# Products with values placed behind the next pair's first transposes in two attentions

**Profile.** How to read it: one execution, slowest core, us unless ns; L and a number is a source line. 1 busy time by engine, 2 the same in 40 slices (tenths; PEclk the granted TensorE clock), 3 DMA queues, 4 the chain that set the end, 5 groups by cost and what they waited for, 6 DMA issues and landing times.

```text
span 1288.4 us, 20889 instructions
## 1 busy us (share of the span) xinstructions
PE 1251.0 (97%) x7936; PEld 1111.4 (86%) x7936; DVE 954.4 (74%) x1261; ACT 697.8 (54%) x1010; POOL 174.5 (14%) x177
## 2 busy tenths in 40 slices
PE   7999899999999999999999998999999999999998
PEld 6899788888978887888889998888888989788886
DVE  4897687776677768777656696999856877899943
ACT  5475555554446655555445334766544766566632
POOL 3011211017120002000010512000131401100000
PEclk8999899999999999999999999999999999999999
DMA  7534398755545345766555456976555634676541
GB/s 255 183 124 129 99 252 217 218 176 184 192 153 160 129 124 163 198 178 186 180 196 167 146 189 174 259 196 194 180 180 171 199 130 132 183 198 190 193 167 65
DMA packets 278101, 225.78 MB, mean 175 GB/s; under 512 B 8560, under 2 KB 264576, under 8 KB 277776
## 3 DMA queue, kind: packets, MB, share of 16 engines
q1 hardware_dynamic: 274768, 213.94, 54.8%
q0 software_dynamic: 2848, 10.58, 2.8%
q10 hardware_dynamic: 416, 0.31, 0.1%
HBM read 223.72 MB, written 2.64 MB: 176 GB/s over the span
## 4 chain that ended last, share of the span: by engine, by line
PE 88%; DVE 7%; ACT 2%; issue 1%; DMA 1%; POOL 1%; SPq 0%; POOLq 0%; ACTq 0%; DVEq 0%
PE ps L1658 31%; PE ps L1659 16%; PE ps L1649 8%; PE ps L1650 7%; PE ps L1651 7%; PE ps L1657 4%; DVE wlo L1053 3%; PE ps L1656 2%; DVE x L1083 2%; PE ps L1899 2%; PE ps L1866 1%; PE ps L1865 1%; PE ps L1864 1%; PE ps L1916 1%; ACT whi L708 1%; PE ps L1945 1%
## 5 line engine op out<-in xcount | busy, mean ns | idle before, releaser
L1053 DVE TENSOR_TENSOR wlo<-raw,whi 128x2048 fp32r<-128x2048 f32 (+1 forms) x204 | 465.8, 2284 | 127.2 <-ACT whi L708 127.1
L708 ACT CAST whi<-raw 128x2048 fp32r<-128x2048 f32 (+1 forms) x204 | 383.0, 1881 | 136.7 <-PE ps L1659 52.7
L1658 PE MATMUL ps<-x,whi 128*128 128x512 f32 x1232 | 445.3, 400 | 11.3 <-DVE x L1083 11.3
L1659 PE MATMUL ps<-x,wlo 128*128 128x256 f32 x1232 | 346.1, 281 | 0.0
L1658 PEld LDWEIGHTS ps<-x,whi 128*128 128x128 f32 x1232 | 232.5, 189 | 61.8 <-DVE x L1083 13.5
L1649 PE MATMUL ps<-x,whi 128*128 128x256 f32 x936 | 275.1, 294 | 9.3 <-DVE wlo L1053 2.5
L1650 PE MATMUL ps<-x,whi 128*128 128x256 f32 x936 | 265.9, 284 | 0.0
L1651 PE MATMUL ps<-x,wlo 128*128 128x256 f32 x936 | 265.7, 284 | 0.0
L1659 PEld LDWEIGHTS ps<-x,wlo 128*128 128x128 f32 x1232 | 233.5, 190 | 7.4
L1649 PEld LDWEIGHTS ps<-x,whi 128*128 128x128 f32 x936 | 179.7, 192 | 19.0 <-issue 7.5
L1650 PEld LDWEIGHTS ps<-x,whi 128*128 128x128 f32 x936 | 179.9, 192 | 0.3
(11 more groups left out here) (196 smaller groups left out, 1561.0 us busy)
## 6 DMA issues: line engine op xcount, KB each, us to landing
raw<-in_ffn_w_in SPq DMA_DIRECT2D x88, 512.0 KB, 5.0
raw<-in_ffn_w_gate SPq DMA_DIRECT2D x44, 512.0 KB, 4.0
raw<-in_ffn_w_up SPq DMA_DIRECT2D x44, 512.0 KB, 5.3
raw<-in_ffn_w_out SPq DMA_DIRECT2D x38, 512.0 KB, 4.3
raw<-in_ffn_w_down SPq DMA_DIRECT2D x32, 512.0 KB, 4.0
raw<-in_na_w_qkv SPq DMA_DIRECT2D x24, 512.0 KB, 4.5
raw<-in_od_w_in SPq DMA_DIRECT2D x24, 512.0 KB, 4.6
raw<-in_da_w_qkv SPq DMA_DIRECT2D x22, 512.0 KB, 5.5
```

The source lines that it names most:

```text
L708: nc.scalar.copy(whi[:, c % RING, 0:n], raw[:, c % RING, 0:n]).then_inc(w_hi, 1)
L1053: nc.vector.tensor_tensor(wlo[:, c % RING, 0:n], raw[:, c % RING, 0:n], whi[:, c % RING, 0:n].bitcast(F32), ALU.subtract).then_inc(w_lo, 1)
L1658: mm(dst, hi, x.rearrange("p a t -> p (a t)"), start=start, stop=False)
L1659: return mm(dst[:, 0:S], lo, x[:, 0, :], start=False, stop=False)
```

**Old kernel.**

| | before |
|---|---|
| time, median of 3 runs | 1289.58 us (1287.57 to 1292.93) |
| profiled execution, its time | 1290.17 us |
| profiled execution, its span | 1288.4 us |
| TensorE matmul busy | 1251.0 us (97%) |
| VectorE busy | 954.4 us (74%) |
| ScalarE busy | 697.8 us (54%) |
| chain that ended last, share of TensorE | 88% |
| granted TensorE clock, mean | 0.991 |

**Reference program.**

```python
# second attention (neighbourhood), per head
s = jnp.einsum('bhqd,bhkd->bhqk', qr, kb).astype(jnp.float32) + bias
s = jnp.where(key_mask, s, -jnp.inf)
a = jax.nn.softmax(s, axis=-1)
o = jnp.einsum('bhqk,bhkd->bhqd', a.astype(vb.dtype), vb)
...
h = h + o @ w_o
# third attention, forgetting heads (the others: a bias by distance, also causal)
logits = jnp.einsum('bhqd,bhkd->bhqk', q_i, k).astype(jnp.float32) * ATTN_SCALE
logits = logits + f_i[..., :, None] - fcum[..., None, :]
logits = jnp.where(kpos[None, :] <= qpos[:, None], logits, -jnp.inf)
p = jax.nn.softmax(logits, axis=-1)
o = jnp.einsum('bhqk,bhkd->bhqd', p.astype(v.dtype), v)
```

**Change tried.** In the second and third attention (a = 1 and 2), the products with values of pair j-1 are issued directly behind the transposes of the first head of pair j, in the middle of the odd step. Until now they stood at the end of the even step before. Those of the last pair stay where they were, at the end of step 20, since no next pair follows. The first attention (a = 0) keeps its order. Only TensorE's order is changed; the waits inside `times_v` and the queues of ScalarE and VectorE stay as they are.

```diff
@@ -1967,6 +1967,8 @@
                             times_v(j - 1)
                     elif s % 2 == 1 and 0 <= j < PAIRS:
                         transposes(2 * j)
+                        if j:
+                            times_v(j - 1)
                     elif s % 2 == 0 and 0 <= j - 1 < PAIRS:
                         transposes(2 * j - 1)
 
@@ -2005,7 +2007,7 @@
                     if s % 2 == 0 and 0 <= j - 1 < PAIRS:
                         if a == 0:
                             transposes(j - 1)
-                        else:
+                        elif j == PAIRS:
                             times_v(j - 1)
 
             pe.wait_ge(ones_ok, 1)
```

**Estimate beforehand.** TensorE was taken to bound the stretch (busy 97%, 88% of the chain of waits); +1.8 us in the second attention and -0.3 us in the third summed to +1.5 us, giving 1291.0 us, range 1287.6 to 1294.2.

**Outcome.** The edit hardly moved the run time (+0.39%).

| | before | after |
|---|---|---|
| time, median of 19 runs each | 1291.47 us (1287.12 to 1295.89) | 1295.95 us (1293.98 to 1299.85) |
| ratio to before, 95% interval | | 1.0039 [1.0027, 1.0050] |
| profiled execution, its time | 1290.17 us | 1298.12 us |
| profiled execution, its span | 1288.4 us | 1296.3 us |
| chain that ended last, share of TensorE / VectorE | 88% / 7% | 84% / 10% |

The account below looks back on a forecast made before the run.

Parts of the forecast that it names:

- the filler: Second attention: value products between a pair's scores and first transposes, covering VectorE and ScalarE making probabilities; 1.21 us taken away.
- The wait: Second attention, first transposes of each pair: TensorE would stand some 0.4 us until the first head's probabilities are finished.
- The saved switch: Value products behind transposes: the block could shed about 0.1 to 0.2 us, over 14 moved blocks 1.4 to 2.8 us.
- The term for the third attention: Third attention: scores are narrower, so wait and saving should about cancel; given -0.3 us.
- the later take-out of the values: Later copy-out and remainder of the values: claimed to delay nothing that TensorE needs within a step; no size given.
- The way in which the prediction would have ended faster: Softmax also moves forward, hiding the wait, and the switch saves 0.2 us in all 14 places: about 1286.8 us.
- The sum: Whole kernel: second attention +1.8 us and third attention -0.3 us, together +1.5 us, or 0.1%.

**Why the prediction was wrong.**

The main cause: the value products, which hold TensorE for 1.21 us, had filled the time in which VectorE and ScalarE make the next pair's probabilities. Moved behind the first transposes, they leave TensorE waiting for the probabilities: 0.44 us in each of seven pairs of the second attention, 0.69 us in one and 0.31 us in four pairs of the third. That makes 3.13 + 1.98 = 5.11 us in the traces, and the times differ by 5.0 us. With the two blocks swapped, so that the value products fill that time again, both attentions fell back under the length of before (74.23 and 68.66 us against 74.47 and 68.95); the kernel's time stayed 0.19% above, outside the two attentions. With the first head's scaling on VectorE left out and TensorE's order as changed, the kernel took 1290.86 us beside 1290.62 before. And with the value products in their old place but the first head's transposes 1.08 us earlier, the wait came too, and the kernel took 1297.42 us.

Step by step:

- That the move takes the filler from between scores and transposes, so that TensorE comes too early for the probabilities, was right. The wait was put at some 0.4 us per pair of the second attention. The transposes start 0.37 us late and then take 0.06 us more than where they follow products at once, together 0.43 of the 0.44 us that a pair lost: nearly the forecast size.
- The saved switch failed. The prediction read the gap of 0.21 us ahead of the value products, where the other products follow each other at 0.12, as a cost that goes away if the block stands behind transposes, 0.1 to 0.2 us in each of 14 places. It does not go away: in the kernel before a product starts 0.36 us behind the start of the first head's transposes (441.19 to 441.55), while the value products, where they follow the transposes without a wait, start 0.53 us behind it. The pairs of the third attention that don't wait show it as well: 8.40 us per pair after, 8.39 before. In the second attention, with TensorE's order as changed and the wait taken away by leaving out the first head's scaling, a pair took 9.03 us against 9.02 before. With the value products ahead of the transposes it took 8.98, so 0.04 us is the most that neighbourhood gave. This term turned the forecast for the second attention into +0.25 us per pair, where +0.44 was measured, and into +1.8 us in all, where it was +3.1.
- The term for the third attention failed outright: -0.3 us was given for it, on the ground that its scores are narrower and that wait and saving would cancel; it was +1.98 us. The prediction worked out no pair of this attention. In pair 1 the scaling takes 1.25 us instead of 0.55, in the kernel before too, where it was hidden. From pair 4 on the bias of a head takes two instructions of 0.73 us together instead of one of 0.55, which makes VectorE's part 0.36 us longer for two heads. Only pairs 2 and 3 came out even.
- That the later take-out of the values delays nothing TensorE needs was right: with transposes and value products both another 0.72 us later the kernel took 1291.08 us beside 1290.62 before, and a pair of the second attention 9.02 us, as before.
- The way in which the prediction would have ended faster, that the softmax moves forward and hides the wait, did not happen. The probabilities were ready 4.75 us behind the start of the pair's scores both before and after. The softmax hangs on these scores, which TensorE issues itself; the chain of waits shows scores, VectorE and transposes in one row, so a wait at the transposes pushes the next scores back.

The sum was therefore short by 3.6 us: about 1.3 in the second attention and 2.3 in the third. The starting point added to the miss: the forecast of 1291.0 us stands on 1289.58, the median of three runs, where nineteen gave 1291.47, so of the 4.95 us between 1291.0 and the measured median of 1295.95 some 1.9 come from no step of the argument.

**What to carry to other kernels.**

When a block is moved on an engine that is never idle, ask which latency of another engine it was covering, and compute the slack of the next instruction that waits: here 441.19 us for the transposes against 440.33 for the probabilities, 0.86 us, less than the 1.21 us of the value products. Do this for every kind of iteration, also the one whose bias takes an instruction more and the one that meets a busy neighbour engine, since the slack is that of each. Don't book a gap ahead of a block as a cost that a move can save until a row shows two such blocks side by side without it.

**What the hardware showed.**

- The wait is larger than its row says. The waits of TensorE give 0.22 us for a pair that lost 0.44: the matmul records overlap, the one before still counts as running for 0.28 us after its start, while the starts are 0.12 us apart. The distance of starts, 442.26 to 442.75, is what to read.
- In the third attention's pair 1, GpSimd ran 16 instructions (L677) from 1023.95 us over 11.66 us while VectorE's two scalings of the first head took 1.25 us together; in pair 0, before GpSimd had begun them, and in pair 2, after they had ended, they took 0.55. The Trainium skill ("SBUF — State Buffer", Who interferes with whom) says that a `tensor_scalar`, which is what this scaling is, can enter a mode in which it contends with GpSimd for a shared pair of ports if its operands meet certain conditions, and that the one which issues first blocks the other. The durations agree with that; no run here took the GpSimd work away, so the cause is not shown.
- The spread between runs of one kernel follows the mean granted clock of TensorE: the 27 runs of the kernel before go from 1287.34 us at 0.994 to 1295.57 us at 0.986, about 1 us for each 0.001. A difference of 2 us between two kernels, as in the run with the blocks swapped, has to be read at equal clock or from the trace.
- The two profiled executions differ by 7.9 us, 2.8 more than the two attentions make. Of these, 1.0 us lies ahead of the second attention's first scores, where both kernels run the same program, 0.2 between the two stretches, and 1.5 behind the third attention's last value products. In the 26 us from there on the granted clock of TensorE was 0.93 in the changed kernel and 1.00 in the one before. It was 0.93 also in the two runs that keep the changed order without its wait, which took about as long as the kernel before (1291.08 and 1290.86 us beside 1290.62), and 1.00 in the other two. With one profile for each kernel it stays open whether that comes with the order or is chance.
